# Recurrence stage of a hybrid encoder layer: output-gate groups after the key-query products, the third normalization and the third state sums moved ahead

### What is the reference?

```python
def hgrn2_scan(q, k, v, g):          # one direction, chunks of 64
    def step(state, inp):
        qt, kt, vt, gt = inp
        b = jnp.cumsum(gt, axis=2)
        ...
        a = jnp.einsum('bhtk,bhtsk,bhsk->bhts', qt, decay, kt)
        o = jnp.einsum('bhts,bhsv->bhtv', a, vt) + jnp.einsum('bhtk,bhkv->bhtv', qt * jnp.exp(b), state)
        b_last = b[:, :, -1:, :]
        state = jnp.exp(b_last[:, :, 0, :])[..., None] * state + jnp.einsum('bhsk,bhsv->bhkv', kt * jnp.exp(b_last - b), vt)
        return state, o
    ...

def hgrn2_bidirectional(hq, hi, hog, hf_fwd, hf_bwd, lb_fwd, lb_bwd, norm_g):
    q = jax.nn.silu(hq)
    # per direction: f = lb + (1 - lb) * sigmoid(fpre); k = (1 - lb) * sigmoid(-fpre); g = log f
    o = hgrn2_scan(q, k_f, v, g_f) + flip(hgrn2_scan(flip(q), flip(k_b), flip(v), flip(g_b)))
    o = o * lax.rsqrt(jnp.mean(jnp.square(o), axis=-1, keepdims=True) + RMS_EPS)
    return o * norm_g * jax.nn.silu(hog)
```

### What does the change do?

For heads 0 to 2 the first output-gate group no longer closes `hg_alpha`; the four groups now stand behind `hg_A` 1, 2 and 3 (one in each of the steps m = 0, 1, 2, ahead of `hg_O`) and behind `hg_O` 3. ScalarE's third root mean square of a head stands ahead of three of the four exponentials `hg_E` of the next head, with the two evictions of transposed keys spread between them. For heads 1 to 3 the third `KV` step stands ahead of the second query group. The index of projection groups and so their banks are the same as before, since their order among themselves is.

```diff
--- before.py
+++ after.py
@@ -417,17 +417,17 @@
                 v = [("p", "v", 0, n) for n in v_order[10:]]
                 return (v[0:2] + [("T", 1), ("KV", 0), v[2], ("KV", 1)] + v[3:6] + [("KV", 2), q[0], ("KV", 3), q[1], ("T", 2),
                         q[2], ("KV", 4), q[3], f[0], ("KV", 5), f[1], f[2], ("T", 3), ("KV", 6), f[3], g[0], ("KV", 7)]
-                        + g[1:] + og[0:1])
-            head = [("KV", 0), q[0], ("yT", 2), ("KV", 1), q[1], ("KV", 2), ("yT", 3), q[2], q[3], ("KV", 3)]
+                        + g[1:])
+            head = [("KV", 0), q[0], ("yT", 2), ("KV", 1), ("KV", 2), q[1], ("yT", 3), q[2], q[3], ("KV", 3)]
             if h < 3:
                 return head + [f[0], ("T", 2), f[1], ("KV", 4), f[2], ("KV", 5), ("T", 3), f[3], ("KV", 6), g[0], g[1],
-                               ("KV", 7), g[2], g[3], og[0]]
+                               ("KV", 7), g[2], g[3]]
             mt = four("mt", 3)
             return (head + [mt[0], ("T", 2), mt[1], ("KV", 4), mt[2], mt[3], ("KV", 5), ("T", 3), og[0], ("KV", 6), og[1],
                             og[2], ("KV", 7), og[3]] + four("mk", 3) + [("p", "mv", 3, 0), ("p", "mv", 3, 1)])
 
         def hg_beta(h):
-            return four(HGO, h)[1:] if h < 3 else [("p", "mq", 3, n) for n in range(16)]
+            return four(HGO, h) if h < 3 else [("p", "mq", 3, n) for n in range(16)]
 
         v_order = [x for n in range(8) for x in (n, 15 - n)]
         hg_first = four(HGF, 0) + four(HGB, 0) + [("p", "v", 0, n) for n in v_order[:10]]
@@ -928,8 +928,10 @@
                     if m + 1 < 8:
                         hg_A(h, m + 1)
                     if h < 3 and m < 3:
-                        hg_proj(HGO, h, m + 1)
+                        hg_proj(HGO, h, m)
                     hg_O(h, m)
+                    if h < 3 and m == 3:
+                        hg_proj(HGO, h, m)
                     if h == 3:
                         hg_proj("mq", 3, 2 * m)
                         hg_proj("mq", 3, 2 * m + 1)
@@ -1227,13 +1229,13 @@
                     hg_X(h + 1, 1, 0)
                     hg_E(h + 1, 0, 0)
                     hg_X(h + 1, 1, 1)
+                    hg_sq(h, 2)
+                    hg_rms(h, 2)
+                    hg_ktok(h + 1, 0)
                     hg_E(h + 1, 0, 1)
                     hg_E(h + 1, 1, 0)
+                    hg_ktok(h + 1, 1)
                     hg_E(h + 1, 1, 1)
-                    hg_ktok(h + 1, 0)
-                    hg_sq(h, 2)
-                    hg_rms(h, 2)
-                    hg_ktok(h + 1, 1)
                 else:
                     for b in range(4):
                         for n in range(4 * b, 4 * b + 4):
```

### What does the profiler show before the change?

How to read it: one execution, slowest core, us unless ns; L and a number is a source line. 1 busy time by engine, 2 the same in 40 slices (tenths; PEclk the granted TensorE clock), 3 DMA queues, 4 the chain that set the end, 5 groups by cost and what they waited for, 6 DMA issues and landing times.

```text
span 1392.8 us, 18999 instructions; the slowest of 8 cores (1384.4 to 1392.8 us)
## 1 busy us (share of the span) xinstructions
PE 1259.7 (90%) x7608; PEld 608.1 (44%) x7608; DVE 780.9 (56%) x1275; ACT 522.4 (38%) x924; POOL 264.4 (19%) x244
## 2 busy tenths in 40 slices
PE   0898999989687779899999997898999999999996
PEld 0444555444334345444444443444444444444442
DVE  2861111057677782444454444997647556464798
ACT  0444777575666653642222221443130211213100
POOL 0007151014233241024444432000000000000000
PEclk9999999999898989999999999999999999999998
DMA  9511004001101142584334424505242312230122
GB/s 204 174 57 40 15 29 62 1 16 16 16 16 16 16 91 61 69 182 80 64 65 74 75 76 97 130 1 79 43 61 31 60 32 31 32 59 1 46 91 106
DMA packets 43080, 84.09 MB, mean 60 GB/s; under 512 B 2672, under 2 KB 25584, under 8 KB 41968
## 3 DMA queue, kind: packets, MB, share of 16 engines
q0 software_dynamic: 30480, 39.85, 20.2%
q1 hardware_dynamic: 12512, 43.03, 9.2%
HBM read 110.66 MB, written 12.06 MB: 88 GB/s over the span
## 4 chain that ended last, share of the span: by engine, by line
PE 67%; DVE 19%; ACT 5%; DMA 4%; issue 3%; POOL 1%; SPq 0%; DVEq 0%; POOLq 0%; ACTq 0%
PE pp L1037 15%; PE pp L998 12%; PE pp L1048 10%; PE pp L1003 6%; PE pp L821 5%; DVE big L1313 4%; PE pp L744 3%; DVE big L1507 3%; PE pp L713 3%; PE pp L741 2%; PE pp L756 2%; PE pp L717 2%; ACT big L1058 2%; DMA big<-x 2%; PE pp L818 2%
## 5 line engine op out<-in xcount | busy, mean ns | idle before, releaser
L1058 ACT ACTIVATE big<-pp 128x512 f32<-128x512 f32 (+4 forms) x610 | 387.3, 651 | 667.9 <-PE pp L1037 266.5
L1313 DVE TENSOR_TENSOR big<-pp,big 128x512 f32<-128x512 f32 (+2 forms) x496 | 320.7, 655 | 305.7 <-ACT big L1058 133.5
L1037 PE MATMUL pp<-big 128*128 128x512 bf16 x1024 | 225.6, 381 | 0.0
L1048 PE MATMUL pp<-big 128*128 128x512 bf16 x1024 | 222.4, 379 | 0.0
L998 PE MATMUL pp<-big 128*128 128x512 bf16 x768 | 181.5, 379 | 1.2 <-ACT big L1058 1.2
L1048 PEld LDWEIGHTS pp<-big 128*128 128x128 bf16 x1024 | 100.1, 98 | 121.3 <-issue 0.6
L1037 PEld LDWEIGHTS pp<-big 128*128 128x128 bf16 x1024 | 99.8, 98 | 119.1 <-issue 1.7
L821 PE MATMUL pp<-big 128*128 128x512 bf16 x512 | 126.5, 401 | 13.6 <-ACT big L1058 13.6
L998 PEld LDWEIGHTS pp<-big 128*128 128x128 bf16 x768 | 74.9, 98 | 91.9 <-issue 1.3
L1003 PE MATMUL pp<-big 128*128 128x512 bf16 x384 | 98.6, 379 | 0.0
L170 POOL DMA_DIRECT2D big<-w_ff x16 | 13.1, 822 | 375.3 <-PE pp L1037 165.0
(11 more groups left out here) (104 smaller groups left out, 1212.4 us busy)
## 6 DMA issues: line engine op xcount, KB each, us to landing
big<-x SPq DMA_DIRECT2D x32, 512.0 KB, 5.4
big<-w_ff POOLq DMA_DIRECT2D x16, 1024.0 KB, 10.4
y<-big SPq DMA_DIRECT2D x23, 512.0 KB, 2.6
big<-w_mg POOLq DMA_DIRECT2D x8, 768.0 KB, 9.7
big<-lnp SPq DMA_DIRECT2D x8, 512.0 KB, 12.2
big<-w_hgs POOLq DMA_DIRECT2D x16, 256.0 KB, 4.1
big<-nab SPq DMA_DIRECT2D x8, 448.0 KB, 3.7
big<-y SPq DMA_DIRECT2D x7, 512.0 KB, 20.3
```

Source lines behind the costliest of these rows:

```text
L1037: pe.go(e.matmul(out=bk, lhsT=w1[g % 2][:, kc, fb * 128:(fb + 1) * 128], rhs=x1T[:, kc, tb * 512:(tb + 1) * 512], start=(kc == 0), stop=(k ...
L1048: pe.go(e.matmul(out=bk, lhsT=hT[g_ % 3][:, fb, i * 128:(i + 1) * 128], rhs=w2[g_ % 3][:, fb, hf * 512:(hf + 1) * 512], start=(g_ == g and ...
L1058: act.go(e.activation(out=out, in_=in_, func=func, scale=scale), s)
L1313: dve.go(e.tensor_tensor(out=out, in0=in0, in1=in1, op=op), s)
```

### What were the times without the change?

| | |
|---|---|
| time, median of 3 (lowest to highest) | 1398.54 us (1397.62 to 1399.46) |
| profiled execution, its own time | 1393.84 us |
| span of its slowest core (all cores) | 1392.8 us (1384.4 to 1392.8) |
| PE busy | 1259.7 us, 90% of the span |
| DVE busy | 780.9 us, 56% |
| ACT busy | 522.4 us, 38% |
| POOL busy | 264.4 us, 19% |
| chain that ended last | PE 67%, DVE 19%, ACT 5%, DMA 4%, issue 3%, POOL 1% |
| PE waited at L821 for ACT | 13.6 us in 4 waits, the longest 4.3 us |

### What was predicted before the run?

A chain through ScalarE, VectorE and TensorE at the three passages between heads was taken as the bound; three passages at about 1.5 us make 4.5 us off 1398.54, giving 1394.0 us, range 1390.5 to 1398.5.

### What happened to the run time?

Run time went down by 0.63%.

The changed kernel took 1389.83 us in the median of 7 executions, the kernel before 1397.62 us (7 executions on the same chip): ratio 0.9937, 95% interval 0.9921 to 0.9954, so 8.8 us less. Two executions of the changed kernel, with one die at a lower granted clock, took 1540 and 1553 us; they are in its median and not in the ratio; the two medians differ by 7.8 us.

The account below looks back on a forecast made before the run.

Parts of the forecast that it names:

- the wait of the group is not removed: Last gate group's 4.33 us bank wait stays; about 1.6 us of output and key-query products are done inside it.
- the first wait: ScalarE's second reciprocal exponential, held 1.15 us by a key product behind VectorE's fifth mask: 1.15 us gained per passage.
- 1.5 us per passage: Estimate that the next head's states come 1.5 us earlier, not 3.8, at each of three passages between heads.
- perhaps 1 us more: Possible extra gain per passage if the last gate group runs at a higher clock than its 3.49 us show.
- the third root ahead of the exponentials: ScalarE's third root before three exponentials ends VectorE's 3.84 us wait and lets the transposed keys out early.
- the late last exponential: Holds decays 2 to 3 us beyond the estimate, losing about 1 us per passage: 1401.5 us; slower given 0.07.
- the third key-value sums: Moving them gives almost nothing, since the states keep VectorE busy there.

### Why was the prediction right in direction and too small?

**The main cause.** The last of the four output-gate groups waits until ScalarE has moved the first one out of its PSUM bank. In TensorE's in-order list it stood ahead of the third output products and of the fifth key-query product, so those waited with it; VectorE stood idle for 5.09 us ahead of its fifth mask, and behind that mask, in VectorE's own list, stand the next head's keys and last scan. With only this one group moved behind the fourth output products, the kernel took 0.9932 of the time before (0.9917 to 0.9947), as fast as the whole change (0.9937, 0.9921 to 0.9954), and the distance from the first state of head 1 to that of head 2 fell from 62.1 to 59.0 us.

**Right: the wait of the group is not removed.** The prediction held that the bank comes free no sooner and that the gain is the work done meanwhile. The group started 11.55 us after the logarithms' table load before and 11.5 to 11.8 us in the changed kernel, and TensorE's wait ahead of it shrank by 1.9 us, from 4.33 to 2.39, where 1.6 us were forecast.

**The step that failed: the gain was taken from the first wait alone.** The prediction took 1.15 us from the wait of ScalarE's second reciprocal exponential for a key product behind the mask. This part is right: with the gate groups alone moved (ScalarE's order and the key-value steps as before, 0.9939 of the time before), that exponential came 1.10 us sooner. But the prediction followed the chain to the first wait that ends and stopped there. The third reciprocal exponential had a wait of its own, 1.97 us for the keys, which were late since VectorE's last scan was queued behind the same mask (before it ran at 420.49, with the change at 415.02). Both waits end. With the gate groups alone moved, at the low clock, the third exponential came 3.15 us sooner and the distance from head 1 to 2 was 3.1 us shorter, where 1.5 us per passage were put into the sum. Three passages of 3.15 us make 9.4 us; the predicted sum was 4.5.

**Mis-sized: the clock.** The prediction allowed "perhaps 1 us more" for the gate group and left it out of the sum. Behind the 4.33 us of idle time TensorE was granted 0.65 of its clock in a stretch of 4 us that holds most of the group, and the group took 3.49 us; at the full clock it takes 1.90. With the wait filled by eighteen useless matmuls it took 1.90 us in every passage, the next head's first state came 1.6 us sooner, and the kernel took 0.9965 of the time before (0.9953 to 0.9978). That is a real second effect, but not what made the measured gain: with the one group moved alone, it took 2.8 to 3.6 us in all passages of the profile, and the whole gain was there. The Trainium skill, TensorE: Matmul & The Clock Gate, Part 1, says that the clock gate follows how busy the array has recently been, and that its watch runs freely, without regard to the kernel. The traces agree with the first, by the 0.65 behind the idle stretch and the 1.90 us in all 24 passages where it was filled, and they fit the second: behind a shorter wait either clock was granted. In the changed kernel, with 1.61 us of work in the 4 us ahead of the group, the next 4 us had 1.00 of the clock; with the gate groups alone moved, 1.57 us of work were followed by 0.59; and with ten matmuls in the wait the group, behind the same 2.17 us of idle time, took 1.90 us in ten passages and about 3.1 to 3.6 us in fourteen.

**Wrong: the third root ahead of the exponentials helps.** The prediction put the end of VectorE's 3.84 us wait for the third root on the side of the gain, though not in full. That wait lay beside the path, since the scaled block is not what the next states need first; they need the transposed keys and the decays. ScalarE's new order alone made the kernel slower, 1.003 (1.002 to 1.004): the first state comes about 0.5 us sooner, but the last exponential comes behind both key evictions, and VectorE then waits 1.67 us for the decays. Together with the moved gate groups this costs about 1.2 us per passage: where the gate group ran slowly, the distance from head 1 to 2 was 60.2 to 60.3 us with the new ScalarE order (in the changed kernel with its key-value step put back) and 58.9 to 59.1 us with ScalarE's old order. The time of the changed kernel does not show this cost: it took 0.9937 of the time before, against 0.9939 with the gate groups alone moved. What makes up for it is not shown. The profiles point to the clock: the gate group of the changed kernel ran at the full clock in 8 of 24 passages, against none with the gate groups alone moved. But each kernel has one profile, and why the new order would be granted the full clock more often is open. The prediction had named the late last exponential as the strongest way to a loss; it was there, and was outweighed by a gain twice as large as reckoned.

**Right: the third key-value sums bring almost nothing.** With that step put back the changed kernel took 0.9936 of the time before (0.9917 to 0.9955), against 0.9937, and where the gate group ran at the full clock the distance from head 1 to 2 was 58.4 us in both.

The Trainium skill, Perfetto Trace Analysis, Optimization Strategy, advises to take the gaps between slices on the engine of interest, find what blocks them and make that start sooner or end faster. Here it holds with one addition: the 4.33 us gap on TensorE shrank only to 2.39 us, and the gain came from what had been queued behind it, a mask that came 5.6 us sooner.

### What carries over to other kernels?

When an instruction waits long in an in-order list and what it waits for cannot come sooner, look at what stands behind it in the list: work that feeds another engine goes ahead of it, and here one group of eight matmuls was worth 0.7%. Follow the release through the other engine's list to the end, past the first wait that disappears, since what stood behind the mask in VectorE's list was worth another 2.0 us, beside the 1.1 us of the exponential that waited first. A long wait that vanishes is no gain by itself: putting VectorE's scaling first removed 3.84 us of wait and made the kernel slower.

### What did the runs show of the hardware?

Useless matmuls in a wait made the kernel faster: eighteen of them, 4.05 us, took the time to 0.9965 (0.9953 to 0.9978), as TensorE kept 2.4 GHz for the group behind: the granted clock was 1.00 from the first of them to the end of that group on the slowest core, and the group took 1.90 us in all 24 passages. Half a filling is a matter of luck: behind ten matmuls and 2.17 us of idle time the same group had the full clock in 10 of 24 passages, and the ratio was 1.0006 (0.998 to 1.0033). Nearly the same stretch can also go with either clock: with the gate groups alone moved it fell to 0.59 behind 2.43 us of idle time, and in the changed kernel it stayed at 1.00 behind 2.39 us, with 1.57 and 1.61 us of work in the 4 us ahead of the group. And a clock kept up in one place may be missed in another: from head 1 to 2 the first query group of the next head took 2.9 to 3.1 us with eighteen, where before the full clock was back by then and it took 1.90.
